# Order of the tensor engine's work in a hyena item: next filter's spectrum, then inverse transform

## What was changed

In each item the tensor engine does the spectrum of the next filter directly behind the transposes of the next signal, and the inverse transform behind it. The bank numbers and the scalar engine's copies out of PSUM follow that order. The vector engine does both filter butterflies ahead of both recombinings in all items; in the sample's items the first recombining had stood ahead of them.

```diff
@@ -462,9 +462,9 @@
         uk[0], n = n, n + npair(0) + 1
         for i in range(NI):
             uz[i], n = n, n + npair(i)
-            ui[i], n = n, n + 8
             if i + 1 < NI:
                 uk[i + 1], n = n, n + npair(i + 1) + 1
+            ui[i], n = n, n + 8
         f_units = n
@@ -1124,9 +1124,8 @@
                 signal_dft(i)
                 if i + 1 < NI:
                     to_time(i + 1)
+                    filter_dft(i + 1)
                 inverse(i)
-                if i + 1 < NI:
-                    filter_dft(i + 1)
@@ -1354,6 +1353,7 @@
                 if i + 1 < NI:
                     time_copy(i + 1)
+                    filter_copy(i + 1)
                 for ct in range(2):
...
-                if i + 1 < NI:
-                    filter_copy(i + 1)
@@ -1712,16 +1710,10 @@
-                if ITEMS[i][0] == 0:
-                    filter_butterfly(i + 1, 0)
-                    filter_butterfly(i + 1, 1)
-                    recombine(i, 0, 3 * i + 5)
-                    recombine(i, 1, 3 * i + 5)
-                else:
-                    recombine(i, 0, 3 * i + 3)
-                    filter_butterfly(i + 1, 0)
-                    filter_butterfly(i + 1, 1)
-                    recombine(i, 1, 3 * i + 5)
+                filter_butterfly(i + 1, 0)
+                filter_butterfly(i + 1, 1)
+                recombine(i, 0, 3 * i + 5)
+                recombine(i, 1, 3 * i + 5)
                 dve.wait_ge(S["f_tz"], TR0[i + 2])
                 butterfly(i + 1, 2, tz)
```

## The computation

```python
def _long_conv(z, h_fwd, h_bwd, skip):
    length = z.shape[1]
    c = z.shape[-1]
    kcirc = jnp.concatenate([h_fwd, jnp.zeros((1, c), jnp.float32), h_bwd[:0:-1]], axis=0)
    zf = z.astype(jnp.float32)
    spec = jnp.fft.rfft(zf, n=2 * length, axis=1) * jnp.fft.rfft(kcirc, axis=0)[None]
    y = jnp.fft.irfft(spec, n=2 * length, axis=1)[:, :length]
    return y + zf * skip.astype(jnp.float32)
...
    filt = _hyena_filters(s, fw1, fb1, fw2, fb2, fw3, fb3, fw4, ffreq)
    zz = hx1.astype(f32) * _long_conv(hv, filt[:, 0, 0], filt[:, 0, 1], skip[0])
    zz = hx2.astype(f32) * _long_conv(zz, filt[:, 1, 0], filt[:, 1, 1], skip[1])
```

## Baseline

| what | before |
|---|---|
| median time | 3217.34 us (3214.1 to 3224.85) |
| profiled execution, its time | 3229.49 us |
| profiled execution, its span | 3227.7 us |
| PE busy | 3054.9 us (95%) |
| DVE (vector engine) busy | 1367.8 us (42%) |
| ACT (scalar engine) busy | 765.4 us (24%) |
| mean granted clock of the tensor engine | 0.966 |
| matmuls of `spectrum` (L1047), 2368 | 558.7 us busy, 50.8 us idle before them |
| matmuls of `inverse` (L1098), 768 | 250.6 us busy, 1.2 us idle before them |

### Its profile

One profiled execution on the slowest core, in us unless ns is written; L12 is line 12 of the kernel. 1 busy time (PEld: TensorE's weight loads), 2 busy tenths in 40 slices (PEclk: granted clock), 3 DMA queues, 4 the chain that ended last, 5 costly groups with the idle time before them and its releaser, 6 DMA issues.

```text
span 3227.7 us, 36251 instructions
## 1 busy us (share of the span) xinstructions
PE 3054.9 (95%) x14634; PEld 1876.5 (58%) x14634; DVE 1367.8 (42%) x2273; ACT 765.4 (24%) x1572; POOL 378.1 (12%) x599
## 2 busy tenths in 40 slices
PE   5999999999999999899999999988859999999998
PEld 3444446575757667666766666665624444444477
DVE  5454431323333221355555555677757213222243
ACT  4332322333333333311101111111124112100032
POOL 0000000000000000222222222222300000000000
PEclk8999999999999999599999999999979999999999
DMA  6422220111111000310011001212063103000022
GB/s 226 166 88 75 90 89 22 37 34 37 34 39 45 24 20 14 129 57 30 28 43 56 30 30 41 69 34 66 28 213 100 40 20 131 27 26 26 26 77 88
DMA packets 106046, 198.11 MB, mean 61 GB/s; under 512 B 4879, under 2 KB 82951, under 8 KB 105368
## 3 DMA queue, kind: packets, MB, share of 16 engines
q1 hardware_dynamic: 90520, 120.95, 11.5%
q0 software_dynamic: 15216, 68.56, 5.6%
q10 hardware_dynamic: 144, 6.29, 0.6%
HBM read 147.45 MB, written 54.62 MB: 63 GB/s over the span
## 4 chain that ended last, share of the span: by engine, by line
PE 58%; DVE 5%; issue 2%; DMA 0%; ACT 0%; POOL 0%; DVEq 0%; SPq 0%; POOLq 0%; ACTq 0%
PE ps L897 21%; PE ps L1047 15%; PE ps L1140 8%; PE ps L1098 7%; PE ps L1042 3%; PE ps L986 2%; PE ps L1013 1%; PE ps L998 1%; PE ps L1116 1%; DVE mem L1614 1%; DVE mem L1615 0%; DVE mem L1698 0%; DVE mem L1619 0%; DVE mem L1621 0%; DVE mem L1624 0%
## 5 line engine op out<-in xcount | busy, mean ns | idle before, releaser
L897 PE MATMUL ps<-mem 128*128 128x512 f16 (+1 forms) x8448 | 1543.8, 343 | 46.9 <-DVE mem L623 28.6
L897 PEld LDWEIGHTS ps<-mem 128*128 128x128 f16 x8448 | 842.8, 102 | 712.5 <-issue 60.9
L1047 PE MATMUL ps<-mem 128*128 128x256 f32 x2368 | 558.7, 394 | 50.8 <-issue 27.3
L1047 PEld LDWEIGHTS ps<-mem 128*128 128x128 f32 x2368 | 457.1, 196 | 181.8 <-issue 97.2
L1549 DVE TENSOR_TENSOR mem<-ps,mem 128x512 f32<-128x512 f32 (+2 forms) x144 | 80.4, 558 | 499.2 <-PE ps L986 430.9
L1098 PE MATMUL ps<-mem 128*128 128x256 f32 (+1 forms) x768 | 250.6, 486 | 1.2 <-POOL mem L847 1.2
L1140 PE MATMUL ps<-mem 128*128 128x512 f32 x576 | 249.9, 592 | 0.9 <-DVE mem L1745 0.9
L1098 PEld LDWEIGHTS ps<-mem 128*128 128x128 f32 x768 | 144.7, 190 | 99.1 <-issue 89.6
L1140 PEld LDWEIGHTS ps<-mem 128*128 128x128 f32 x576 | 109.4, 190 | 133.4 <-issue 130.1
L1302 ACT ACTIVATE mem<-ps 128x512 f32<-128x512 f32 (+1 forms) x144 | 72.3, 502 | 478.4 <-PE ps L998 478.4
L1643 DVE TENSOR_TENSOR mem<-ps,mem 128x512 f32<-128x512 f32 x96 | 66.4, 692 | 251.8 <-PE ps L1047 251.8
(11 more groups left out here) (149 smaller groups left out, 2330.8 us busy)
## 6 DMA issues: line engine op xcount, KB each, us to landing
mem<-in_w_in SPq DMA_DIRECT2D x44, 1024.0 KB, 5.2
s_uc<-mem POOLq DMA_DIRECT2D x24, 768.5 KB, 3.9
mem<-s_uc SPq DMA_DIRECT2D x12, 1024.0 KB, 5.8
s_og<-mem POOLq DMA_DIRECT2D x72, 132.0 KB, 2.0
mem<-s_og POOLq DMA_DIRECT2D x12, 792.0 KB, 5.0
mem<-c_dec SPq DMA_DIRECT2D x8, 1152.0 KB, 5.8
s_hn<-mem POOLq DMA_DIRECT2D x1, 6912.0 KB, 19.6
mem<-s_hn SPq DMA_DIRECT2D x3, 2304.0 KB, 18.9
```

The costliest lines, as they stand in the source:

```text
L897: mm = pe.matmul(out, lhs(a, k), rhs(b, k), start=(k == 0 and x == 0), stop=(k == KD - 1 and x == 2))
L1047: mm = pe.matmul(out, ftab[:, P * tab:P * tab + P], a[:, comp, FQ * c:FQ * c + FQ], start=(x == 0), stop=(x == len(terms) - 1))
```

## Measured

New time over old: 1.0896, so slower.

| what | before | after |
|---|---|---|
| median time | 3216.5 us (3214.1 to 3224.9, 4 runs) | 3506.0 us (3503.3 to 3509.4, 4 runs) |
| ratio to before, 95% interval | | 1.0896 (1.0874 to 1.0917) |
| profiled execution, its time | 3229.5 us | 3506.0 us |
| profiled execution, its span | 3227.7 us | 3504.2 us |
| mean granted clock | 0.966 | 0.928 |

The kernel became 289.5 us slower, 9.0%. First the page of the kernel after: part 1, and from part 5 the matmul groups of the stage (busy, mean ns, then idle before and what ended most of it).

A forecast was written before the change was run, and what follows sets the result against it. The tensor engine was taken to bound the kernel between 1375 and 2344 us. Waits of 207 us and some 50 us of clock made 3217 + 257, about 3475 us, 8 times in 10 between 3425 and 3515.

The forecast's parts named there:

- the clock: Matmuls behind most of the 30 new or longer waits: lower granted clock loses 2 to 3 us each, 40 to 75 us.
- The first wait: Ahead of the next filter's spectrum: its first butterfly ends late, 6.9 us per prompt item, about 5.7 us per sample item.
- The second wait: Between inverse and signal's spectrum: second recombining and signal's butterfly exposed, about 12.7 us per prompt item, 8.8 us per sample item.
- The sum of the waits: Over the items: 137 us in prompt items, 58 us in sample items, some 12 in the mixed item, 207 us.
- The way to the other side: Sample items: early spectrum removes the 6.2 us waits, new ones stay hidden, ending near 3170 us; chance of faster 0.02.
- the butterfly ahead of the first recombining: Sample items: without the first recombining ahead, the first filter butterfly ends about 5.7 us after the tensor engine is ready.

## Review

### Why the prediction was right, and which term was too small

The main cause of the 289.5 us is that the tensor engine's new order exposes two chains of the vector engine that the old order had covered with matmuls: idle time ahead of the spectra rose from 50.8 to 256.4 us, and the granted clock, which halves in these waits and stays low behind them, made the same matmuls 70.7 us longer.

- Direction and size: 3475 us with a range of 3425 to 3515 was forecast, 3506.0 was measured. The mechanism was right, exposed waits and a lower clock behind them. The distance of 31 us is the clock, put 21 us too low, and 13 us by which the profiled execution before was above its median, less 3 us of small differences.
- The first wait, for the butterfly of the next filter, was put at 6.9 us in a prompt item and 5.7 in a sample item, from where the butterfly had ended in the kernel before. It is 6.88 and 5.66 us. With half of the inverse put back ahead of the filter's spectrum it was gone in the prompt items, while the other wait stayed at 12.37 us, and the kernel took 3374.2 us.
- The second wait, for the second recombining and the signal's butterfly behind the inverse, was put at 12.7 and 8.8 us. It is 12.36 and 8.89 us. With the second half of the filter's spectrum put back behind the inverse it fell to 0.27 us in the prompt items, while the first stayed at 6.89, and the kernel took 3358.5 us. So the two chains are separate causes, of about equal weight: these two runs gave back 131.8 and 147.5 us.
- The sum of the waits was put at 207 us and is 205.6.
- The term that was too small is the clock. It was put at 2 to 3 us for most of 30 waits, 40 to 75 us, and went into the sum as 50 us. It is 70.7 us. Filling the waits showed what they cost in all, 90.6 us or 3.0 us for each of the 30, the upper end of the 2 to 3; the 50 us had taken only a part of the waits at that price. The size came from one 10.0 us wait later in the kernel, where 1.12 + 7.86 us of matmuls take 0.60 + 5.34 us at full clock. Behind a 12.36 us wait of the changed kernel the loss is (3.78 - 1.99) + (2.07 - 1.12) + (3.67 - 1.99) = 4.4 us; behind a 6.88 us wait it is 27.77 - 25.27 = 2.5 us. Extra matmuls that fill the waits took 92.0 us off the changed kernel (3506.0 to 3414.0) with the releases unmoved, which shows that the clock is the reason for the longer matmuls. About 20 of the 90.6 us by which the matmuls of the spectra and of the filter generation became shorter had been lost in the kernel before too, in its sample items with their waits of 3.89 and 1.2 to 2.5 us; the prediction did not see that loss in its rows (9.69 us for matmuls that take about 8.0 us at full clock).
- The rest of the distance to 3506 is the 13 us by which the profiled execution before was above its median. Its cause is open. If it is the clock, the change costs more than 70.7 us of clock against a typical execution.
- The way to the other side, that the early spectrum takes away the 6.2 us of waits in a sample item and the new waits stay hidden, did not come: those waits became 14.6 us. The filter's butterfly begins as soon as GpSimd's last sum over the new filter is there, and the end of the second recombining begins with the inverse's last result, so neither could start earlier. The signal's butterfly behind them could, by the kernel's waits: an estimated 6.1 of the 12.36 us, its length, are there because the vector engine's program puts it last. The prediction took that order as given, and no run changed it.
- The vector engine's new order went into the prediction's sum for the sample items (the butterfly ahead of the first recombining), but what it costs by itself was not argued. Done alone, in the kernel before, it gave 3219.3 against 3220.5 us. It cannot be left out of the change: a recombining waits for the inverse, which now stands behind the spectrum, which waits for the butterfly.

On the clock, the Trainium skill (TensorE: Matmul & The Clock Gate, Part 1: The HAM clock gate) says that the halved state is the default and that activity releases it. By that rule, the trace agrees: 0.50 from about 1501 us on, 4 us into the wait, 0.50 until about 1518 us, 9 us into the new work, and a mean of 1.00 over the stage once the waits are filled.

### What to carry to other kernels

When in-order engines hand work to each other, the block that stands between a producer's result and its next use is the cover for the other engine's chain: before two blocks are swapped, write down for each which chain runs under it, and how long that chain is. Here, in the prompt items, both covers (24 us of inverse, 25 us of spectrum) were larger than the chains (6.9 and 12.4 us), so the old order had no wait there and the new one had both. The waits could be read from the old trace within 0.4 us. To each one, add the clock that the tensor engine loses behind it, as a range over several waits, for equal waits did not lose the same. Then look whether a part of the exposed chain could run earlier, as the signal's butterfly here.

### What the runs showed of the hardware that was not expected

The low clock outlasted the waits, and the loss behind a wait is not fixed by its length. In the changed kernel it was 2.5 us behind 6.88 us and 4.4 us behind 12.36 us, but two equal waits of 8.89 us were followed by different losses, 4.4 and 2.4 us:

```profile
2457.99 3.78 PE L1047 MATMUL ps<-mem 128*128 128x256 f32 x8 [8.89 <-DVE mem L1622]
2461.70 2.07 PE L1042 MATMUL ps<-mem 64*128 64x512 f32 x2
2463.70 3.66 PE L1047 MATMUL ps<-mem 128*128 128x256 f32 x8
...
2554.34 3.78 PE L1047 MATMUL ps<-mem 128*128 128x256 f32 x8 [8.89 <-DVE mem L1622]
2558.06 1.71 PE L1042 MATMUL ps<-mem 64*128 64x512 f32 x2
2559.69 1.99 PE L1047 MATMUL ps<-mem 128*128 128x256 f32 x8
```

In the kernel before, the matmuls behind a wait of 3.89 us already took 9.69 us, against 8.01 us in the kernel with the waits filled. Behind its shorter waits both are found: eight matmuls took 1.99 us, as at full clock, behind 2.26 us, and 2.87 us behind 2.46 us of another sample item:

```profile
2128.96 9.86 PE L1047 MATMUL ps<-mem 128*128 128x256 f32 x36 [3.90 <-issue]
2141.28 2.87 PE L1047 MATMUL ps<-mem 128*128 128x256 f32 x8 [2.46 <-DVE mem L1624]
```

And 1112 matmul records (556 matmuls of float32, two records each) with 238.2 us of busy time, whose results nobody reads, made the changed kernel 92.0 us faster, because they stood only where the tensor engine had to wait anyway.
